# A mixture-of-experts stage whose weight rows are dealt to the partitions in neighbouring groups of 8 and 2

## Chip, cores and metric

The kernel runs on one core of one Trainium2 chip. The metric is the device time of one launch in microseconds (us). Before the change the median of 3 runs is 3272.02 us (3271.79 to 3274.97). All data are fp32.

## What is computed

One decoder layer over 1024 tokens of width 1024: a layer norm, three token mixers, another layer norm, and then a mixture of experts (MoE) with a shared expert and a per-layer embedding, and a last layer norm. The change touches the routed experts alone. Each token goes to 8 of 64 experts, and each expert computes, for its tokens x:

```python
gate, up = jnp.split(x @ w_gu, 2, axis=-1)      # w_gu (1024, 512), gate and up 256 wide each
y = (jax.nn.silu(gate) * up) @ w_down           # w_down (256, 1024)
acc[token] += weight_of_token * y
```

## The kernel before

The program is a sequence of stages with barriers between them. The last but one, the routed stage (lines 1595 to 1889), goes through the 64 experts in order of their number of tokens ("ranks", fullest first). `rank_rows(r)` gives each rank a fixed number of token rows n: 216 for ranks 0 and 1, 192 for 2 and 3, 176 for 4 to 7, 168 for 8 to 15, 152 for 16 to 23, 144 for 24 to 31, 136 for 32 to 35, and 128 for the other 28. Tokens beyond these go through a spill loop of 128 rows a turn (one turn here). Ranks 0 to 35 have two chunks of rows: A with 128 and B with the n - 128 others.

For each rank:

- SP loads the expert's `w_gu` (2 MB) and `w_down` (1 MB) into a ring of 5 buffers (lines 1645 and 1648). A buffer is loaded again as soon as the matmuls of the expert 5 ranks earlier have read it.
- POOL gathers the expert's token rows (1088 floats each) by an indirect DMA two ranks ahead (line 1661), and adds the finished rows into `acc_scratch` in HBM by an indirect DMA (line 1666). It waits for each such add to land before it issues the next one. The gathers and the adds share POOL's one queue.
- PE transposes each chunk's rows in 8 pieces of 128 columns (`transposes`, line 1711). The rows are the stationary operand and are loaded by LDWEIGHTS; the identity is the moving operand.
- PE computes gate and then up (`gate_up`, line 1718): the weights are the stationary operand, 128 columns at a time, and the transposed tokens are the moving one. Each fp32 matmul shows as two LDWEIGHTS and two MATMUL instructions, so an expert has 64 of each.
- ACT applies Silu (L1805), DVE multiplies by up (L1863), giving `hidT` with hidden unit on the partition and two halves f.
- PE computes the down projection (`down`, line 1726), with `hidT` stationary and 512 columns of `w_down` moving: 8 instructions for a chunk. ACT (L1795) and DVE (L1839) scale the two halves of the result on their way out of PSUM.

PE's order within rank r is written by hand: gate and up of r, the A transposes of r+1, down of A of r, the B transposes of r+1, down of B of r. Down of B reuses the PSUM banks of down of A, so it waits until ACT and DVE have emptied them.

Before the change, partition p of the buffer `gu` holds rows p, 128+p, 256+p, ... of `w_gu` (8 pieces of 2 KB), and partition p of `dn` holds rows p and 128+p of `w_down` (2 pieces of 4 KB).

Of the kernel before, what the change touches and what calls it, by code (L numbers as in the profile page):

```python
# [14 lines left out]
P = 128  # L15
SEQ = 1024
D = 1024
NT = SEQ // P
KD = D // P
# [5 lines left out]
FF = 256  # L25
# [44 lines left out]
def rank_rows(r):  # L70

    for last, rows in ((2, 216), (4, 192), (8, 176), (16, 168), (24, 152), (32, 144), (36, 136)):
        if r < last:
            return rows
    return P
# [69 lines left out]
def build(nc, a, out):  # L145

    ctx = ExitStack()
    with ctx:
# [14 lines left out]
        PS = ctx.enter_context(nc.psum_tensor("banks", [P, 8, 512], F32))  # L163
# [118 lines left out]
        with nc.Block() as block:  # L282
            @block.sync
            def _(sp):
                xv = a["x"][0].rearrange("(t p) d -> p t d", p=P)
                for i in range(4):
                    sp.dma_start(h[:, 2 * i:2 * i + 2, :], xv[:, 2 * i:2 * i + 2, :]).then_inc(a_x[i], 16)
                for g in range(2):
                    sp.dma_start(r_ring[g], w_cols(R_GROUPS[g], W)).then_inc(r_w[g], 16)
                sp.dma_start(bias3, row("b_in", 0, 3 * W)).then_inc(r_par, 16)  # L290
                sp.wait_ge(a_h, NT)
                sp.dma_start(h_d, h).then_inc(h_saved, 16)
# [1169 lines left out]
        with nc.Block() as block:  # L1462
# [144 lines left out]
            "gate", "xt", "xa", "xv", "g", "u", "sl", "hid", "dn", "ya", "yv", "out"))  # L1607
        (s_w, s_idx, s_in, s_gate, s_xt, s_xe, s_gu, s_sl, s_hid, s_dn, s_y, s_out) = (sem("s_" + n) for n in (
            "w", "idx", "in", "gate", "xt", "xe", "gu", "sl", "hid", "dn", "y", "out"))
        gu_v = a["exp_w_gu"].rearrange("e (k p) n -> e p k n", p=P)  # L1610
        dn_v = a["exp_w_down"].rearrange("e (f p) n -> e p f n", p=P)

        def more(r):
            return rank_rows(r) - P

        def chunks(r):

            return sum(2 if more(q) else 1 for q in range(r))
# [4 lines left out]
        def n_spills(eng):  # L1623
            return eng.value_load(spills[0:1, 0:1], min_val=1, max_val=OVB)

        def by_k(ap, n):
            return ap[:, 0:KD * n].rearrange("p (k n) -> p k n", k=KD)

        def by_f(ap, n):
            return ap[:, 0:2 * n].rearrange("p (f n) -> p f n", f=2)  # L1630
# [7 lines left out]
        with nc.Block() as block:  # L1638
# [68 lines left out]
            @block.tensor  # L1707
            def _(pe):
                def transposes(rows, n):
                    for k in range(KD):  # L1710
                        last = nc.tensor.transpose(PS[:, k // 4, (k % 4) * n:(k % 4 + 1) * n], rows[0:n, k * P:(k + 1) * P],  # L1711
                                                   ident[0:n, 0:n])
                    return last

                def gate_up(weights, x, n, bank, part):
                    for f in range(2):
                        for k in range(KD):
                            last = nc.tensor.matmul(PS[:, bank + part, f * n:(f + 1) * n],  # L1718
                                                    weights[:, k, part * FF + f * P:part * FF + (f + 1) * P],
                                                    by_k(x, n)[:, k, :], start=(k == 0), stop=(k == KD - 1))  # L1720
                    return last

                def down(weights, hid, lo, n):
                    for j in range(2):
                        for f in range(2):
                            last = nc.tensor.matmul(PS[0:n, 6 + j, :], hid[:, f, lo:lo + n], weights[:, f, j * HALF:(j + 1) * HALF],  # L1726
                                                    start=(f == 0), stop=(f == 1))
                    return last

                def rows_in(r):  # L1730
                    c = chunks(r)
                    pe.wait_ge(x_inA[r % 2], 16 * (r // 2) + 16)
                    if c:
                        pe.wait_ge(x_xa, c)
                        pe.wait_ge(x_xv, c)
                    transposes(xgA[r % 2], P).then_inc(x_xt, 1)

                def more_rows_in(r):
                    c = chunks(r)
                    pe.wait_ge(x_inB[r % 2], 16 * (r // 2) + 16)  # L1740
                    pe.wait_ge(x_xa, c + 1)
                    pe.wait_ge(x_xv, c + 1)
                    transposes(xgB[r % 2], more(r)).then_inc(x_xt, 1)

                pe.sem_inc(s_dn, 1)
                rows_in(0)
                more_rows_in(0)
                for r in range(NE):
                    n, c = rank_rows(r), chunks(r)
                    pe.wait_ge(x_wg[r % RING], 16 * (r // RING) + 16)  # L1750
                    pe.wait_ge(x_xa, chunks(r + 1))
                    pe.wait_ge(x_xv, chunks(r + 1))
                    if r >= 2:
                        pe.wait_ge(x_hid, r - 1)
                    gate_up(gu[r % RING], xT[r % 2], n, 2 + 2 * (r % 2), 0).then_inc(x_g, 1)
                    gate_up(gu[r % RING], xT[r % 2], n, 2 + 2 * (r % 2), 1).then_inc(x_u, 1)
                    if r + 1 < NE:
                        rows_in(r + 1)
                    pe.wait_ge(x_hid, r + 1)
                    pe.wait_ge(x_wd[r % RING], 16 * (r // RING) + 16)  # L1760
                    if c:
                        pe.wait_ge(x_ya, c)
                        pe.wait_ge(x_yv, c)
                    down(dn[r % RING], by_f(hidT[r % 2], n), 0, P).then_inc(x_dn, 1)
                    if r + 1 < NE and more(r + 1):
                        more_rows_in(r + 1)
                    if more(r):
                        pe.wait_ge(x_ya, c + 1)
                        pe.wait_ge(x_yv, c + 1)
                        down(dn[r % RING], by_f(hidT[r % 2], n), P, more(r)).then_inc(x_dn, 1)  # L1770

                n = n_spills(pe)
                pe.wait_ge(x_hid, NE)
                with pe.Fori(0, n) as j:
                    pe.wait_ge(s_in, 16 * j + 16)
                    transposes(xgA[0], P).then_inc(s_xt, 1)
                    pe.wait_ge(s_w, 32 * j + 32)
                    pe.wait_ge(s_xe, 2 * j + 2)
                    gate_up(gu[NE % RING], xT[0], P, 2, 0)
                    gate_up(gu[NE % RING], xT[0], P, 2, 1).then_inc(s_gu, 1)  # L1780
                    pe.wait_ge(s_hid, j + 1)
                    pe.wait_ge(s_y, 2 * j + 2)
                    down(dn[NE % RING], by_f(hidT[0], P), 0, P).then_inc(s_dn, 1)
# [201 lines left out]
```

## Time and profile before

| | |
|---|---|
| median of 3 runs | 3272.02 us (3271.79 to 3274.97) |
| time of the profiled execution | 3271.23 us |
| its span, first to last instruction | 3269.4 us |
| mean granted TensorE clock | 0.924 |
| PE busy | 2810.4 us (86% of the span) |
| PEld (weight loads) busy | 1743.6 us |
| DVE, ACT, POOL busy | 837.0, 414.2, 470.8 us |
| loads of `exp_w_gu` | 65, 2048 KB each |
| loads of `exp_w_down` | 65, 1024 KB each |

PE is TensorE's matmul side, PEld its weight-load side, which runs beside it. A matmul's time in the trace contains its way through the array, so neighbouring matmuls overlap and their rate has to be read from the distance of their starts. "granted clock" is the share of the full 2.4 GHz. The DMA share is the mean busy share of the 16 DMA engines; it can read slightly above 1.

### The profile page before, as it was taken

To read this page: it belongs to the slowest core of one execution; us is meant where nothing else is said; L and a number is where in the kernel's file an instruction comes from. 1 tells how busy PE (TensorE), PEld (TensorE's weight loads), DVE (VectorE), ACT (ScalarE), POOL (GpSimd) and SP (SyncE) were. 2 spreads that over 40 slices of the span, in tenths; PEclk is the share of its full clock that TensorE was granted. 3 is DMA by queue.
4 is the path that set the end of the run, shared out by engine and by line. 5 is a ranking of instruction groups with operands and counts; after the bars stand their busy time and mean duration, and the time that the engine had idled before them with its cause. 6 is when DMAs were issued, how large, how long until landed. Compare 5 with 4: busy or idle time off the path is not lost. (4 is left out here: it accounts for less than half of the span.)

```text
span 3269.4 us, 29359 instructions
## 1 busy us (share of the span) xinstructions
PE 2810.4 (86%) x11882; PEld 1743.6 (53%) x11882; DVE 837.0 (26%) x1526; ACT 414.2 (13%) x678; POOL 470.8 (14%) x440
## 2 busy tenths in 40 slices
PE   5999889984597669999999447979999999999991
PEld 3444445434597534444444413437676766688871
DVE  4113544624444311111113321211111111111114
ACT  1001113322221000000000000001111111111110
POOL 2000100001142000000001052002222322222221
PEclk9999998997798689999999567989999999999995
DMA  5010010000000031211210350029988888899973
GB/s 198 26 52 26 26 56 26 26 26 0 1 1 1 0 110 29 58 29 29 80 64 0 142 122 2 0 85 347 268 250 240 259 257 258 257 337 360 361 247 134
DMA packets 179165, 391.64 MB, mean 120 GB/s; under 512 B 14785, under 2 KB 53313, under 8 KB 178145
## 3 DMA queue, kind: packets, MB, share of 16 engines
q1 hardware_dynamic: 153184, 302.67, 26.7%
q0 software_dynamic: 24992, 80.21, 10.8%
q10 hardware_dynamic: 864, 7.02, 0.5%
q8 instruction: 88, 1.44, 0.2%
q14 instruction: 37, 0.30, 0.0%
HBM read 327.48 MB, written 62.39 MB: 119 GB/s over the span
## 5 line engine op out<-in xcount | busy, mean ns | idle before, releaser
L1718 PEld LDWEIGHTS banks<-arena 128*128 128x128 f32 x4160 | 533.4, 192 | 47.9 <-issue 42.6
L1718 PE MATMUL banks<-arena 128*128 128x128 f32 (+7 forms) x4160 | 542.7, 290 | 4.3 <-DMA arena<-in_exp_w_gu 3.5
L1726 PE MATMUL banks<-arena 128*128 128x512 f32 (+6 forms) x808 | 365.2, 594 | 17.4 <-DVE arena L1839 15.4
L1130 PE MATMUL banks<-arena 128*128 128x512 f32 x768 | 340.7, 596 | 16.5 <-DMA arena<-in_w_branch 13.1
L363 PE MATMUL banks<-arena 128*128 128x512 f32 x640 | 278.5, 595 | 1.9 <-PEq L368 1.0
L1666 POOL DMA_INDIRECT acc_scratch<-arena x100 | 154.4, 1544 | 700.2 <-DVE arena L1839 437.2
L1130 PEld LDWEIGHTS banks<-arena 128*128 128x128 f32 x768 | 145.2, 190 | 205.0 <-issue 205.0
L1726 PEld LDWEIGHTS banks<-arena 128*128 128x128 f32 (+6 forms) x808 | 121.9, 160 | 185.3 <-issue 162.9
L363 PEld LDWEIGHTS banks<-arena 128*128 128x128 f32 x640 | 121.2, 190 | 157.9 <-issue 157.9
L1136 PE MATMUL banks<-arena 128*128 128x512 f32 x384 | 172.7, 592 | 0.5 <-DMA arena<-y_ret_scratch 0.5
L356 PE MATMUL banks<-arena 128*128 128x512 f32 x384 | 168.6, 600 | 1.6 <-PEq L282 0.9
L1863 DVE TENSOR_TENSOR arena<-arena,banks 128x256 f32<-128x256 f32 (+7 forms) x64 | 29.4, 460 | 480.1 <-PE banks L1718 417.6
L1839 DVE TENSOR_SCALAR arena<-banks,arena 128x512 f32<-128x512 f32 x100 | 74.7, 747 | 292.7 <-PE banks L1726 292.7
L1661 POOL DMA_INDIRECT arena<-hx_scratch,arena x100 | 97.2, 972 | 250.9 <-POOLq L160 212.2
L1711 PE MATMUL banks<-arena 128*128 128x128 f32 (+6 forms) x808 | 94.6, 258 | 39.3 <-DMA arena<-hx_scratch,arena 37.9
L356 PEld LDWEIGHTS banks<-arena 128*128 128x128 f32 x384 | 73.5, 192 | 96.3 <-issue 96.3
L1136 PEld LDWEIGHTS banks<-arena 128*128 128x128 f32 x384 | 72.4, 189 | 93.2 <-issue 91.9
L412 PE MATMUL banks<-arena 128*128 128x512 f32 x256 | 118.4, 606 | 0.0
L1711 PEld LDWEIGHTS banks<-arena 128*128 128x128 f32 (+6 forms) x808 | 82.3, 142 | 67.1 <-DMA arena<-hx_scratch,arena 40.6
L1488 PE MATMUL banks<-arena 128*128 128x512 f32 x128 | 69.1, 684 | 55.2 <-issue 29.1
L1204 PE MATMUL banks<-arena 128*128 128x512 f32 x256 | 110.9, 592 | 2.0 <-PEq L1102 2.0
L1517 PE MATMUL banks<-arena 128*128 128x512 f32 x256 | 112.5, 591 | 0.0
(332 smaller groups left out, 2590.0 us busy)
## 6 DMA issues: line engine op xcount, KB each, us to landing
arena<-in_exp_w_gu SPq DMA_DIRECT2D x65, 2048.0 KB, 14.9
arena<-in_exp_w_down SPq DMA_DIRECT2D x65, 1024.0 KB, 7.8
arena<-in_w_in SPq DMA_DIRECT2D x10, 2048.0 KB, 9.1
arena<-in_w_in SPq DMA_DIRECT2D x24, 512.0 KB, 6.0
arena<-in_w_branch SPq DMA_DIRECT2D x24, 256.0 KB, 6.3
arena<-in_x SPq DMA_DIRECT2D x4, 1024.0 KB, 9.8
h_scratch<-arena SPq DMA_DIRECT2D x1, 4096.0 KB, 13.1
arena<-in_w_out SPq DMA_DIRECT2D x2, 2048.0 KB, 12.0
```

The costliest lines, as they stand in the source:

```text
L356: last = nc.tensor.matmul(PS[:, bank, :], hT[:, k, t * P:(t + 1) * P], wt[:, k, :], start=(k == 0), stop=(k == KD - 1))
L363: last = nc.tensor.matmul(PS[:, bank, :], wt[:, k, ct * P:(ct + 1) * P], hT[:, k, half * HALF:(half + 1) * HALF], start=(k == 0), stop=(k ...
L412: last = nc.tensor.matmul(PS[:, job % 2, :], ring[g % 2][:, k, (j // 2) * P:(j // 2 + 1) * P], hT[:, k, (j % 2) * HALF:(j % 2 + 1) * HALF] ...
L1130: last = nc.tensor.matmul(PS[:, b, :], wm[u][:, k, n, :], hT[:, k, hs], start=(k == 0), stop=(k == KD - 1))
L1136: last = nc.tensor.matmul(PS[:, b + 1, :], wb[u][:, k, n, :], ys[n][:, k, hs], start=(k == 0), stop=(k == CH - 1))
L1204: last = nc.tensor.matmul(PS[:, 4 + job % 4, :], mT[:, k, t * P:(t + 1) * P], wo[:, k, j * HALF:(j + 1) * HALF], start=(k == 0), stop=(k = ...
L1517: last = nc.tensor.matmul(PS[:, q % 2, :], hT[:, k, t * P:(t + 1) * P], wg[:, k, js], start=(k == 0), stop=(k == KD - 1))
L1661: nc.gpsimd.indirect_dma_start(out=rows[0:n, :], out_offset=None, in_=hx_d, in_offset=bass.IndirectOffsetOnAxis(ap=slot_i[0:n, block:block ...
L1666: nc.gpsimd.indirect_dma_start(out=acc_d, out_offset=bass.IndirectOffsetOnAxis(ap=slot_i[0:n, block:block + 1], axis=0), in_=rows[0:n, :], ...
L1711: last = nc.tensor.transpose(PS[:, k // 4, (k % 4) * n:(k % 4 + 1) * n], rows[0:n, k * P:(k + 1) * P], ident[0:n, 0:n])
L1718: last = nc.tensor.matmul(PS[:, bank + part, f * n:(f + 1) * n], weights[:, k, part * FF + f * P:part * FF + (f + 1) * P], by_k(x, n)[:, k ...
L1726: last = nc.tensor.matmul(PS[0:n, 6 + j, :], hid[:, f, lo:lo + n], weights[:, f, j * HALF:(j + 1) * HALF], start=(f == 0), stop=(f == 1))
```

## The change

The rows of each expert's matrices are dealt to the partitions in neighbouring groups. Partition p now takes rows 8p to 8p+7 of `w_gu`, one contiguous piece of 16 KB in HBM, and rows 2p and 2p+1 of `w_down`, one piece of 8 KB. The order of the contraction must match: transpose k now takes columns k, 8+k, 16+k, ... of the token rows (a step of 8 floats, 32 bytes), and half f of the hidden units is now units f, 2+f, 4+f, ..., so that `gate_up` reads its stationary operand with a step of 2 floats (8 bytes). The numbers of instructions, their shapes, the waits, the order and all other operands stay as they are.

```diff
-        gu_v = a["exp_w_gu"].rearrange("e (k p) n -> e p k n", p=P)
-        dn_v = a["exp_w_down"].rearrange("e (f p) n -> e p f n", p=P)
+        gu_v = a["exp_w_gu"].rearrange("e (p k) n -> e p k n", p=P)
+        dn_v = a["exp_w_down"].rearrange("e (p f) n -> e p f n", p=P)
...
-                        last = nc.tensor.transpose(PS[:, k // 4, (k % 4) * n:(k % 4 + 1) * n], rows[0:n, k * P:(k + 1) * P],
+                        last = nc.tensor.transpose(PS[:, k // 4, (k % 4) * n:(k % 4 + 1) * n], rows[0:n, 0:D].rearrange("s (p k) -> s k p", k=KD)[:, k, :],
                                                    ident[0:n, 0:n])
...
                             last = nc.tensor.matmul(PS[:, bank + part, f * n:(f + 1) * n],
-                                                    weights[:, k, part * FF + f * P:part * FF + (f + 1) * P],
+                                                    weights[:, k, part * FF:(part + 1) * FF].rearrange("p (c f) -> p f c", f=2)[:, f, :],
                                                     by_k(x, n)[:, k, :], start=(k == 0), stop=(k == KD - 1))
```

## Rows read from the trace of the kernel before

**Rows 1.** The page's first part: engine, busy us, share, instructions.
```profile
PE 2810.4 (86%) x11882; PEld 1743.6 (53%) x11882; DVE 837.0 (26%) x1526; ACT 414.2 (13%) x678; POOL 470.8 (14%) x440
```
**Rows 2.** Busy time by stretch of 100 us, clock, DMA share, GB/s.
```profile
2500.00:2600.00 100.00, 97.88 (x559) 70.96 (x558) 17.77 (x40) 14.41 (x28) 28.40 (x23) 1.00 0.86 248
3000.00:3100.00 100.00, 100.00 (x714) 84.37 (x713) 17.70 (x35) 14.81 (x27) 23.21 (x18) 1.00 1.04 360
```
**Rows 3.** Waits, 2200 to 3170 us: in total, times, longest; PE, then SP.
```profile
PE banks L1711 <- DMA arena<-hx_scratch,arena: 23.3, 1, 23.3
PE banks L1726 <- DVE arena L1839: 15.4, 35, 1.0
PE banks L1718 <- DMA arena<-in_exp_w_gu: 3.5, 1, 3.5
...
SPq L1648 <- PE banks L1726: 370.3, 58, 8.5
```
**Rows 4.** Timeline, 3000 to 3024 us: start, us, engine, line, count (128-row rank).
```profile
3011.24 7.31 PE L1718 MATMUL banks<-arena 128*128 128x128 f32 x64
...
3018.27 0.91 PEld L1711 LDWEIGHTS banks<-arena 128*128 128x128 f32 x8
```
**Rows 5.** Landing of the gathers, 2700:2850, then 2950:3050; of `w_gu`, 3050:3140.
```profile
DMA to landing us min/median/max: 3.9/4.6/8.4
...
DMA to landing us min/median/max: 9.4/10.0/11.0
...
DMA to landing us min/median/max: 21.2/21.2/21.2
```
**Rows 6.** DMA issues: count, KB each, median us to landing (2 KB, then 16 KB pieces).
```profile
arena<-in_w_in SPq DMA_DIRECT2D x10, 2048.0 KB, 9.1
...
y_lru_scratch<-arena SPq DMA_DIRECT2D x1, 2048.0 KB, 6.3
```
**Rows 7.** Timeline of the stage's start, 2196 to 2213 us.
```profile
2196.60 0.41 SPq L1645 DMA_DIRECT2D arena<-in_exp_w_gu  x1
...
2204.62 1.97 PE L1711 MATMUL banks<-arena 128*128 128x128 f32 x8 [23.26 <-DMA arena<-hx_scratch,arena]
...
2207.10 0.15 DVE L1851 TENSOR_SCALAR arena<-arena 88x1 f32 x1 [2.23 <-DMA arena<-hx_scratch,arena]
...
2209.43 0.47 ACT L1788 ACTIVATE arena<-banks 128x352 f32<-128x352 f32 x1 [2.21 <-PE banks L1711]
...
2212.89 14.88 PE L1718 MATMUL banks<-arena 128*128 128x216 f32 x64 [3.49 <-DMA arena<-in_exp_w_gu]
```
**Rows 8.** Groups by shape: count, busy us, mean ns, idle before (loads of L1718, L1726, L1312 last).
```profile
L1718 PEld LDWEIGHTS banks<-arena 128*128 128x128 f32 x4160 | 533.4, 192 | 47.9 <-issue 42.6 <-DMA arena<-in_exp_w_gu 3.8 <-DVE arena L1884 1.2
...
L1718 PE MATMUL banks<-arena 128*128 128x128 f32 x1856 | 214.3, 276 | 0.8 <-DVE arena L1884 0.8
...
L1711 PE MATMUL banks<-arena 128*128 128x128 f32 x520 | 69.2, 277 | 37.9 <-DMA arena<-hx_scratch,arena 37.9
...
L1726 PEld LDWEIGHTS banks<-arena 128*16 128x16 f32 x64 | 5.6, 95 | 20.0 <-issue 16.0 <-ACT arena L1795 4.0
...
L1711 PEld LDWEIGHTS banks<-arena 16*128 16x128 f32 x64 | 4.6, 138 | 6.1 <-issue 6.1
...
L1312 PEld LDWEIGHTS banks<-arena 128*128 128x128 f32 x128 | 27.4, 333 | 21.2 <-DMA arena<-in_pad_id 21.2
```
**Rows 9.** Timeline, 2440 to 2475 us (a rank with 40 B rows).
```profile
2441.14 0.57 PEld L1711 LDWEIGHTS banks<-arena 40*128 40x128 f32 x8 [0.76 <-issue]
...
2441.35 0.75 DVE L1839 TENSOR_SCALAR arena<-banks,arena 128x512 f32<-128x512 f32 x1 [2.44 <-PE banks L1726]
...
2442.24 3.60 PE L1726 MATMUL banks<-arena 128*40 128x512 f32 x8 [0.41 <-DVE arena L1839]
```
**Rows 10.** Timeline, 3000 to 3024 us: two adds of finished rows.
```profile
3001.61 1.58 POOL L1666 DMA_INDIRECT acc_scratch<-arena  x1 [8.57 <-DVE arena L1839]
...
3013.07 1.58 POOL L1666 DMA_INDIRECT acc_scratch<-arena  x1 [8.57 <-DVE arena L1839]
```

## The prediction

> **What bounds the kernel now.** I read the page's engine totals first: PE is busy 2810.4 us of 3269.4 [rows 1], so any change must take time from PE's line or fill a hole in it. The change lies in the routed stage, from about 2197 to 3217 us of the span. The busy times by stretch say what limits it: 97.88 us of 100 on PE in the ranks with two chunks and 100.00 of 100 in those with 128 rows, at granted clock 1.00, which is 2.4 GHz [rows 2]. The DMA engines look just as full (share 0.86, later 1.04), which would tempt one to call the stage bound by its loads. The waits decide: in 970 us PE waits for weights once, 3.5 us, and for gathered rows once, 23.3 us, both at the stage's start; the rest is 15.4 us in 35 pieces for DVE's emptying of PSUM [rows 3]. SP, on the other hand, waits 370.3 us for PE to free a `w_down` buffer: the loads wait for PE, not PE for the loads.
>
> In the last 28 ranks the DMA side is at its limit all the same. Gathers that land in 4.6 us before land in 10.0 there, and a weight load takes 21.2 us [rows 5]. A buffer is refilled after its rank's up matmuls and read four ranks later; a rank repeats every 11.46 us (from one add to the next, 3001.61 and 3013.07 us [rows 10]), so the load has some 46 us. The lag of 21.2 us is covered.
>
> **What faster loads are worth.** The number of pieces of a `w_gu` load falls from 1024 to 128. 2 MB in 2 KB pieces lands in 9.1 us (median of 10), 2 MB in 16 KB pieces in 6.3 us [rows 6], so a load may land up to 2.8 us sooner; the latter is a write to HBM, so below this stands no gain. In the steady ranks nothing waits for it: 0 us. What covers it is PE's own work and the ring, and what would be late next if PE were faster is the queue above.
>
> Only the start can gain. PE's chain there: gathered A rows (2204.62), gathered B rows (landed by 2207.10, as DVE's copy of their gate column shows), B transposes, copy out (2209.43, 0.47 us), gate matmuls at 2212.89 released by the first `w_gu` [rows 7]. Were the weights there, the matmuls would start at about 2209.43 + 0.5 + 0.2 = 2210.1: at most 2.8 us gained. Against that, the gathers now share the engines with 16 KB pieces. If they land 1.5 us later (they took some 8 us; a guess between 0 and the 5.1 us worked out under the second rival), the start gains 1.3 us. Both ends: 2.8 gained, 2.3 lost. I take -1.3 us.
>
> **What the strided stationary reads cost.** This is on PE, where nothing hides a slower rate, so it decides the case. First the rates as they are. A plain fp32 weight load takes 95 ns for 16 columns and 192 for 128 [rows 8]: (192 - 95)/112 = 0.87 ns a column, or 111 ns for 128. The gate and up matmuls of a 128-row rank follow each other at (7.31 - 0.28)/63 = 112 ns [rows 4]. Loads and matmuls are thus equally fast, and the load side has no reserve in these 1856 instructions [rows 8]. In the 2304 others (mean width 160 rows by the table of ranks) the matmul takes about 160/128 of 107 ns and a few ns, some 136, a reserve of 25 ns.
>
> *Gate and up, step 2.* No row of this trace shows a strided stationary operand. The ends: no change, since four bytes a column and partition are wanted as before; and half the rate, for which the nearest row is a load at 1.2 GHz, 333 ns against 192 [rows 8], or 213 ns of reading for 128 columns. At that end 1856 x (213 - 112) + 2304 x (213 - 136) = 188 + 177 = 365 us. I take 0: plain loads already read at half the pace of the transposes' loads, as the next paragraph shows, so the port evidently can deliver more than they use.
>
> *Transposes, step 8.* Eight loads of 40 x 128 take 0.57 us [rows 9]; one alone is 138 ns (the row of 16 x 128 in [rows 8]), so they follow at (570 - 139)/7 = 62 ns: this kind reads 128 columns in 62 ns, twice the plain pace. If the stride halves that, they need 111 to 124 ns. For the A chunks (520 instructions) the matmul side takes (7 intervals in 1.04 us less 0.277 us) 109 ns anyhow, and their eight loads span 0.91 us [rows 4], so half pace costs 0 to 15 ns each: 0 to 7.8 us, and 111 ns, the plain pace, gives 1 us. For the B chunks, 36 groups of 8, half pace adds 8 x 49 = 0.39 us a group, 14 us in all. But these transposes run while DVE empties the banks that the next matmuls need: the transposes begin at 2441.14, DVE ends at 2442.10, PE resumes at 2442.24 after 0.41 us of idling [rows 9], and the waits give the same 0.44 us in 35 places [rows 3]. That idle time takes the 0.39 us: 0 us. So half pace costs about 1 us, full pace 0. I take 1 us.
>
> The far end is a quarter of the pace (213 ns, the cold plain load's rate): 520 x (213 - 109) = 54 us, and per B group 8 x (213 - 62) = 1.21 us less 0.41 of cover = 0.80, times 36 = 29 us; together 83 us.
>
> The note on cachelines in the Trainium skill's "SBUF — State Buffer", section "Door 1: The DMA port swizzle", speaks against this change: SBUF is read in lines of 16 bytes, two reads of a line are wanted for full bandwidth, and each step to a new line is paid. By it step 2 in fp32 (two values a line) is free and step 8 (one value a line) is not; it gives no size. That sets the same order as my two choices, and its transposes would cost between the 1 us and the 83 us above.
>
> Nothing else moves: `down` reads the same shapes contiguously, ACT and DVE see the same tiles, SP and POOL issue the same number of DMAs in the same order.
>
> **Sum.** -1.3 (start) + 0 (loads) + 0 (gate and up) + 1 (transposes) = -0.3 us on the profiled execution's 3271.23 us (a span of 3269.4 and 1.8 us around it): 3270.9. The median of the runs is 0.8 us above that execution, so 3271.7, and I predict 3272 us.
>
> **Rivals.**
>
> 1. *The transposes' loads fall out of their cover.* For it: they read twice as fast as any other load, so they are the nearest to a limit of the port. Against it: both covers hold up to about twice the time. It decides from 112 ns a load in A groups and 113 ns in B groups. In full, at 213 ns, +83 us: 3355 us. In part, at 130 ns: 520 x 21 ns = 11 us and 36 x (8 x 68 ns - 410 ns) = 5 us, +16 us: 3288 us.
>
 Half the pieces are 8 KB ones, so +3 to 13 us is more likely than 15.1. From 11.46 us on, POOL's chain sets the pace: 28 ranks x 1.5 = 42 us, less about 14 us that the second output buffer and the present slack take up, +28 us: 3300 us. In full, 28 x 3.6 - 14 = +87 us. Against it: larger pieces also shorten the queue itself, by up to 2.8 us of each 2 MB [rows 6], and where SP's queue is empty the adds pay nothing.
>
> The Trainium skill's "DMA: Bandwidth & Descriptors", section "Queues, rings and completion order", has an engine go round the queues a packet at a time, which is this rival's first step. The growth of the gathers from 4.6 to 10.0 us once the engines are full agrees with some sharing, and doesn't say by what unit.
>
> 3. *Gate and up loads slow down*: up to +365 us, 3637 us; every ns in the 128-row ranks costs 1.9 us. Against it stands the reserve shown by the transposes' pace.
>
> 4. *The start gains more.* All DMA waits of PE are 23.3 + 3.5 = 26.8 us [rows 3], of which 8 us pass after the first load's issue; earlier rows and weights together could give 7 to 10 us: 3264 us. Against it: the A rows' path begins with POOL's issue, which the change leaves alone.
>
> That the change does not do what it says (loads still in 2 KB pieces) would leave 3272 as well.
>
> **How the numbers follow.** What a measurement of this kernel can tell from no change is about 0.2%, 6.5 us. The forecast has 0.60; rival 1 in part 0.10 and in full 0.08; rival 2 0.11; rival 3 0.05; rival 4 0.06. Rivals 1 to 3 are slower: 0.34; same 0.60; faster 0.06. The forecast's own range is 3268 to 3278. The range to hold 8 in 10 goes from 3265, where rival 4 starts to fall out, to 3302, over rival 2's milder price and rival 1 in part; left out are the full prices of rivals 1 to 3 and half of rival 4, about 0.17.
>
> **What would show it.** Loads and starts: the packet count of SP's queue falls by far (about 65 x 896 for `w_gu` alone), and the first gate matmul comes 11 to 18 us after the first load's issue (now 16.3). Gate and up: 64 matmuls of a 128-row rank in 7.3 us as now; a larger number is rival 3. Transposes: the mean of the 16 x 128 loads stays 138 ns or rises to about 190, with PE's idling ahead of the B down matmuls shrinking from 0.41 us towards 0; if it is 0 and the 8 loads of an A group take over 1 us, it is rival 1. Rival 2 would show as PE or DVE waiting for adds or gathers, and as adds released by the landing of the one before in the last 28 ranks. A stage that is shorter by more than 10 us would prove the account of PE's waits wrong.

## The result: 21 us slower

The changed kernel takes 3292.3 us (median of 8 runs, 3288.12 to 3294.24) against 3271.04 us for the kernel before beside it (8 runs). The ratio is 1.0063, 95% interval 1.0052 to 1.0074. The forecast was 3272 us, no change; the time is inside the range of 3265 to 3302, and the kernel moved the way to which the forecast gave 0.34. That it lies inside is luck: the range reached so far up for the prices of rival 1 in part and of rival 2, and neither of them occurred. The profiled execution took 3294.77 us, its span 3292.9.

Executions of the same code reach the routed stage up to several us apart (first `w_gu` load issued between 2195.6 and 2203.7 us over all the kernels here, whose code ahead of it is the same). So I compare the time from the issue of the first `w_gu` load to the end of the span: 3269.4 - 2196.60 = 1072.8 us before, 3292.9 - 2199.24 = 1093.7 us after, 20.9 us more.

The page of the changed kernel, engine totals, the packets and the queues (before: [rows 1]):

```profile
PE 2840.6 (86%) x11882; PEld 1778.0 (54%) x11882; DVE 840.3 (26%) x1526; ACT 418.2 (13%) x678; POOL 470.8 (14%) x440
...
DMA packets 112604, 391.64 MB, mean 119 GB/s; under 512 B 14784, under 2 KB 53312, under 8 KB 94944
...
q1 hardware_dynamic: 86624, 302.67, 26.0%
q0 software_dynamic: 24992, 80.21, 10.6%
```

and SP's queue (q1) on the page of the kernel before:

```profile
q1 hardware_dynamic: 153184, 302.67, 26.7%
```

The change did what it says. SP's queue moves the same 302.67 MB in 86624 packets, and before it was 153184. PE has the same number of instructions and is busy 30.2 us longer. Of these, 13.8 us lie in the transposes (108.4 against 94.6 us busy), nearly all in the B chunks, and mostly fill time in which PE waited for DVE before, so the kernel does not become 30 us slower.

Timeline of the changed kernel, a rank of 128 rows and the start of the next (before: [rows 4, 10]); columns: start, us, engine, line, count:

```profile
3001.99 7.83 PE L1718 MATMUL banks<-arena 128*128 128x128 f32 x64
...
3003.82 1.58 POOL L1666 DMA_INDIRECT acc_scratch<-arena  x1 [9.11 <-DVE arena L1839]
...
3009.54 0.97 PEld L1711 LDWEIGHTS banks<-arena 128*128 128x128 f32 x8
...
3015.81 1.58 POOL L1666 DMA_INDIRECT acc_scratch<-arena  x1 [9.10 <-DVE arena L1839]
```

The 64 gate and up matmuls take 7.83 us and not 7.31, so they follow at (7.83 - 0.285)/63 = 120 ns and not 112. The ranks repeat every 11.99 us and not 11.46: 0.53 x 28 ranks = 14.8 us. The adds are still released by DVE, so neither they nor the loads set the pace.

The groups by shape show where it stops (count, busy us, mean ns):

```profile
L1718 PEld LDWEIGHTS banks<-arena 128*128 128x128 f32 x4160 | 549.3, 198 | 44.8 <-issue 43.3 <-DVE arena L1884 1.2
L1718 PE MATMUL banks<-arena 128*128 128x128 f32 x1856 | 229.5, 285 | 0.8 <-DVE arena L1884 0.8
...
L1718 PE MATMUL banks<-arena 128*128 128x144 f32 x512 | 65.4, 287 | 0.0
...
L1718 PE MATMUL banks<-arena 128*128 128x136 f32 x256 | 31.8, 285 | 0.0
```

and two of them before:

```profile
L1718 PE MATMUL banks<-arena 128*128 128x144 f32 x512 | 65.4, 287 | 0.0
L1718 PE MATMUL banks<-arena 128*128 128x136 f32 x256 | 31.0, 281 | 0.0
```

The mean matmul of 128 columns went from 276 [rows 8] to 285 ns, that of 136 from 281 to 285, and that of 144 stayed at 287. A load with step 2 needs about 120 ns. The eight ranks with 144 columns are busy 65.4/8 = 8.18 us each, so their matmuls follow at (8.18 - 0.29)/63 = 125 ns by themselves and hide it. Those of 136 columns followed at 119 ns before and hide it nearly, those of 128 at 112 ns and do not. The 136-row ranks add 31.8 - 31.0 = 0.8 us.

Timeline of the changed kernel's start (before: [rows 7]):

```profile
2198.96 0.98 POOL L1661 DMA_INDIRECT arena<-hx_scratch,arena  x1 [210.61 <-POOLq L160]
2199.24 0.36 SPq L1645 DMA_DIRECT2D arena<-in_exp_w_gu  x1
...
2206.42 0.33 SPq L1648 DMA_DIRECT2D arena<-in_exp_w_down  x1
...
2211.12 1.97 PE L1711 MATMUL banks<-arena 128*128 128x128 f32 x8 [27.12 <-DMA arena<-hx_scratch,arena]
...
2217.40 0.15 DVE L1851 TENSOR_SCALAR arena<-arena 88x1 f32 x1 [6.03 <-DMA arena<-hx_scratch,arena]
...
2220.41 14.05 PE L1718 MATMUL banks<-arena 128*128 128x216 f32 x64 [0.71 <-DVE arena L1832]
```

Rank 0's A rows are there 12.2 us after POOL's issue of their gather, where it was 8.3; the B rows 18.4 us after it, where it was 10.8. The first gate matmul starts 21.2 us after the first load's issue, where it was 16.3, and it is released by the copy of the B rows and no longer by `w_gu`: 4.9 us lost. Together 14.8 + 0.8 + 4.9 = 20.5 of the 20.9 us.

The transposes that follow rank 0's gate and up split the time in two. Before:

```profile
2227.60 1.04 PE L1711 MATMUL banks<-arena 128*128 128x128 f32 x8
```

and in the changed kernel:

```profile
2234.30 1.05 PE L1711 MATMUL banks<-arena 128*128 128x128 f32 x8
```

From the first load's issue to there it is 31.0 us before and 35.1 after, +4.1; from there to the end of the span 1041.8 and 1058.6, +16.8. The first part grew by 4.1 and not by 4.9 since rank 0's own 64 matmuls took 14.88 us before and 14.05 after, at a mean granted clock of 0.80 and 0.85. Nothing ties that clock to an edit: over the profiles below (the two with larger steps aside) those 64 matmuls take 13.68 to 15.00 us at 0.87 to 0.79 with the old loads, and 13.89 to 14.99 us with the new `w_gu` loads.

### The profile page after: what moved, and what is told of

Read it like the earlier page. It is cut to its first block and busy times, and to the rows that moved or that the text cites. A ratio compares the mean times of both kernels' runs of the same rounds, so it can differ in the third digit from the quotient of the medians.

```text
span 3292.9 us, 29359 instructions
## 1 busy us (share of the span) xinstructions
PE 2840.6 (86%) x11882; PEld 1778.0 (54%) x11882; DVE 840.3 (26%) x1526; ACT 418.2 (13%) x678; POOL 470.8 (14%) x440
## 3 DMA queue, kind: packets, MB, share of 16 engines
q1 hardware_dynamic: 86624, 302.67, 26.0%
## 5 line engine op out<-in xcount | busy, mean ns | idle before, releaser
L1718 PEld LDWEIGHTS banks<-arena 128*128 128x128 f32 x4160 | 549.3, 198 | 44.8 <-issue 43.3
L1718 PE MATMUL banks<-arena 128*128 128x128 f32 (+7 forms) x4160 | 558.1, 294 | 1.5 <-DVE arena L1884 0.8
L1726 PE MATMUL banks<-arena 128*128 128x512 f32 (+6 forms) x808 | 364.9, 593 | 4.3 <-DVE arena L1839 1.2
L1130 PE MATMUL banks<-arena 128*128 128x512 f32 x768 | 341.1, 596 | 16.3 <-DMA arena<-in_w_branch 12.7
L1130 PEld LDWEIGHTS banks<-arena 128*128 128x128 f32 x768 | 145.4, 190 | 205.1 <-issue 205.1
L1726 PEld LDWEIGHTS banks<-arena 128*128 128x128 f32 (+6 forms) x808 | 122.0, 160 | 171.4 <-issue 162.9
L363 PEld LDWEIGHTS banks<-arena 128*128 128x128 f32 x640 | 121.0, 190 | 157.6 <-issue 157.6
L1711 PE MATMUL banks<-arena 128*128 128x128 f32 (+6 forms) x808 | 108.4, 275 | 46.8 <-DMA arena<-hx_scratch,arena 41.6
L1711 PEld LDWEIGHTS banks<-arena 128*128 128x128 f32 (+6 forms) x808 | 99.7, 194 | 74.4 <-DMA arena<-hx_scratch,arena 48.2
L356 PEld LDWEIGHTS banks<-arena 128*128 128x128 f32 x384 | 73.3, 192 | 96.0 <-issue 96.0
L1136 PEld LDWEIGHTS banks<-arena 128*128 128x128 f32 x384 | 72.5, 189 | 92.4 <-issue 91.9
```

The costliest lines, as they stand in the source:

```text
L356: last = nc.tensor.matmul(PS[:, bank, :], hT[:, k, t * P:(t + 1) * P], wt[:, k, :], start=(k == 0), stop=(k == KD - 1))
L363: last = nc.tensor.matmul(PS[:, bank, :], wt[:, k, ct * P:(ct + 1) * P], hT[:, k, half * HALF:(half + 1) * HALF], start=(k == 0), stop=(k ...
L1130: last = nc.tensor.matmul(PS[:, b, :], wm[u][:, k, n, :], hT[:, k, hs], start=(k == 0), stop=(k == KD - 1))
L1136: last = nc.tensor.matmul(PS[:, b + 1, :], wb[u][:, k, n, :], ys[n][:, k, hs], start=(k == 0), stop=(k == CH - 1))
```

## Experiments

Theory A after this reading: the strided stationary reads of gate and up cost 15 us by themselves, and large pieces of the loads delay the gathers at the start by 5. Rival B: the writes of large pieces into SBUF slow PE's reads there.

### Each part alone

```diff
 # gate_step2: the kernel before with
-   weights[:, k, part * FF + f * P:part * FF + (f + 1) * P]
+   weights[:, k, part * FF:(part + 1) * FF].rearrange("p (c f) -> p f c", f=2)[:, f, :]
```

> Only the step of 2 floats in the gate/up stationary reads is added to the kernel before; the loads stay in 2 KB and 4 KB pieces and the transposes contiguous, so the product takes other weights than the reference's (the amount of work is the same). Theory A (the strided stationary read itself is slower): a 128-row rank shows 64 matmuls in 7.83 us and adds every 11.99 us instead of 7.31 and 11.46; the start stays at 16 us from the first load's issue to the first gate matmul; total +15 us, about 3286. Rival B (the stationary reads lose to the 16 KB writes that land in the same buffers meanwhile): 7.31 us and 3271 us, no change.

Measured: 3291.32 us (5 runs) beside 3273.98 (27 runs of the kernel before, which the next three kernels are compared with too); ratio 1.0052, interval 1.0038 to 1.0066. From the first load on the span is 3286.5 - 2198.16 = 1088.3 us, +15.5. The first gate matmul comes 16.5 us after the first load's issue, as before.

```diff
 # loads_only: the kernel before with
-   gu_v = a["exp_w_gu"].rearrange("e (k p) n -> e p k n", p=P)
-   dn_v = a["exp_w_down"].rearrange("e (f p) n -> e p f n", p=P)
+   gu_v = a["exp_w_gu"].rearrange("e (p k) n -> e p k n", p=P)
+   dn_v = a["exp_w_down"].rearrange("e (p f) n -> e p f n", p=P)
```

> Only the loads are changed, to one piece of 16 KB and one of 8 KB a partition; transposes and gate/up read contiguously as before, so the product takes rows in an order that is not the reference's (same amount of work). Theory A: 7.31 us for the 64 matmuls as before, and the start alone is worse, 21 us from the first load's issue to the first gate matmul instead of 16.3: +5 us, about 3276. Rival B: 7.8 us for the 64 matmuls and +20 us, about 3291.

Measured: 3279.35 us (11 runs), ratio 1.0015 (1.0006 to 1.0024). From the first load on 3278.1 - 2200.54 = 1077.6 us, +4.8. The first gate matmul comes 20.8 us after the first load's issue.

```diff
 # transposes_step8: the kernel before with
-   rows[0:n, k * P:(k + 1) * P]
+   rows[0:n, 0:D].rearrange("s (p k) -> s k p", k=KD)[:, k, :]
```

> Only the transposes read with a step of 8 floats; weights and loads as before, so the products mix columns with the wrong rows (same amount of work). Both theories: a transpose's load takes 190 ns instead of 140, eight of an A chunk 0.97 to 1.00 us instead of 0.91 to 0.94, the idle time ahead of the B down matmuls shrinks to about 0, and the total stays within 2 us of 3271.

Measured: 3274.41 us (11 runs), ratio 1.0000 (0.9991 to 1.0009). From the first load on 3269.8 - 2198.23 = 1071.6 us, -1.2.

Timelines of two ranks of 128 rows, first gate_step2:

```profile
3007.85 7.83 PE L1718 MATMUL banks<-arena 128*128 128x128 f32 x64
...
3015.40 0.92 PEld L1711 LDWEIGHTS banks<-arena 128*128 128x128 f32 x8
```

then loads_only:

```profile
3008.20 7.31 PE L1718 MATMUL banks<-arena 128*128 128x128 f32 x64
...
3015.23 0.91 PEld L1711 LDWEIGHTS banks<-arena 128*128 128x128 f32 x8
```

The 7.83 us go with the strided read, whatever the pieces of the loads are, and the large pieces alone leave 7.31 us. Rival B is out. The three parts add up to 15.5 + 4.8 - 1.2 = 19.1 of the 20.9 us. The same split as above says where the 1.8 us are:

| us more than before | first load to the end of rank 0's gate and up | from there to the end |
|---|---|---|
| gate_step2 | -0.9 | +16.5 |
| loads_only | +4.5 | +0.3 |
| transposes_step8 | -1.1 | -0.2 |
| the changed kernel | +4.1 | +16.8 |

The second column adds up (16.6 of 16.8). In the first one gate_step2 and transposes_step8 are about 1 us short only since rank 0's 64 matmuls fell in a stretch of higher granted clock there (13.76 and 13.68 us at 0.87, before 14.88 at 0.80). That the two parts of the slowdown belong to two different edits is shown; what the transposes cost is not told from zero.

### w_down dealt as before

Gate and up need their step of 2 only because `w_down`'s rows are dealt in pairs. With the old dealing for it the stationary reads are contiguous again, and the rest of the change stands.

```diff
 # w_down_as_before: the changed kernel with
-   dn_v = a["exp_w_down"].rearrange("e (p f) n -> e p f n", p=P)
+   dn_v = a["exp_w_down"].rearrange("e (f p) n -> e p f n", p=P)
-   weights[:, k, part * FF:(part + 1) * FF].rearrange("p (c f) -> p f c", f=2)[:, f, :]
+   weights[:, k, part * FF + f * P:part * FF + (f + 1) * P]
```

> The changed kernel with w_down's rows dealt as before (4 KB pieces) and gate/up read contiguously again; w_gu still comes in 16 KB pieces and the transposes keep their step of 8. It computes the reference's function. Theory A: 7.31 us for 64 matmuls, the start worse by 4 to 5 us: about 3276, that is 15 us under the changed kernel. Rival B: most of the slowdown stays, since two thirds of the bytes still come in 16 KB pieces: 7.6 us or more for the 64 matmuls, 3284 or more.

Measured: 3275.35 us (11 runs), ratio 1.0006 (0.9997 to 1.0015), the 64 matmuls in 7.31 us. The first gate matmul comes 17.9 us after the first load's issue (2218.83 - 2200.91), so the start costs 1.6 us and not the 4 to 5 expected: with 4 KB pieces of `w_down` behind those of `w_gu`, DVE waits 3.6 us for the B rows and not 6.0. The slowdown is gone as far as these runs can tell, but nothing is gained either: 16 KB pieces of `w_gu` save nothing.

### Larger steps

```diff
 # read_step4_2: the kernel before, gate/up with step 4, transposes with step 2
+   weights[:, k, :].rearrange("p (c f) -> p f c", f=4)[:, 2 * part + f, :]
+   rows[0:n, k // 2 * 2 * P:(k // 2 + 1) * 2 * P].rearrange("s (p j) -> s j p", j=2)[:, k % 2, :]
 # read_step8_4: gate/up with step 8 (across two of the k), transposes with step 4 in the same manner
```

> The kernel before, with gate/up reading its stationary operand with a step of 4 floats (16 bytes) and the transposes with a step of 2; loads as before; the products take other columns than the reference's (same amount of work). Contiguous plain loads follow at 112 ns, with step 2 at 120; contiguous transposes' loads follow at 62 ns, with step 8 at 107. Theory L (what costs is the number of 16-byte lines that a load touches: 32 contiguous, 64 at step 2, 128 at steps 4 and 8): plain loads at step 4 are clearly slower than 120 ns, near 2 x 112 if lines were all; transposes at step 2 stay near 62 to 70 ns. Rival F (any step over 1 costs one fixed amount): plain loads at 120 ns again, transposes at 107 ns again.

> The kernel before, with gate/up reading with a step of 8 floats and the transposes with a step of 4; loads as before; the products take other columns than the reference's (same amount of work). Theory L: both as many lines as at the next smaller or larger step: plain loads as in the run with step 4, transposes at 107 ns as with step 8. Rival F: 120 and 107 ns. A third way, banks of the memory that a larger step hits more often: plain loads slower at step 8 than at step 4.

Measured (one execution each): 3718.07 and 3741.8 us, beside 3273.19 for the kernel before, so 445 and 469 us more; the prediction's far end for gate and up was 365. Timelines of read_step4_2, a 128-row rank and a B chunk of 40 rows:

```profile
3413.48 14.97 PE L1718 MATMUL banks<-arena 128*128 128x128 f32 x64
...
2405.75 1.03 PEld L1711 LDWEIGHTS banks<-arena 40*128 40x128 f32 x8 [0.76 <-issue]
```

and of read_step8_4:

```profile
3411.68 15.29 PE L1718 MATMUL banks<-arena 128*128 128x128 f32 x64
...
2408.43 1.03 PEld L1711 LDWEIGHTS banks<-arena 40*128 40x128 f32 x8 [0.76 <-issue]
```

In ns from one 128-column load to the next, worked out as in the prediction (the group's time less the mean of one, over the intervals):

| step (floats, bytes) | gate/up loads (plain) | transposes' loads (B chunk, 40 rows) |
|---|---|---|
| 1, 4 | 112 (the matmul alone is near it) | 62 |
| 2, 8 | 120 | 116 |
| 4, 16 | 231 | 117 |
| 8, 32 | 236 | 107 |

Neither theory holds for both kinds. The plain loads follow the count of 16-byte lines roughly: little at two values a line, twice the time from one value a line on. The transposes' loads lose half their pace at the first step already and then no more. Why they differ, and why step 8 is a little faster there than 2 and 4, stays open. The cacheline note in the Trainium skill's "SBUF — State Buffer", section "Door 1: The DMA port swizzle", has two reads of a line suffice for full bandwidth. The plain loads' jump between 8 and 16 bytes agrees with it; their 8 ns at step 2 and the transposes' halving at step 2 do not, nor does 231 ns at step 4 agree with the same note's count of 4 fp32 as free to stride over, and the measurement decides.

### What delays the gathers at the start

Theory T: each DMA engine serves SP's and POOL's queues in turn, a piece at a time, so a gathered row waits for one piece of weights. Rival Q: the gathers are late since SP now issues all five ranks' loads within 7.5 us, where it was held up for 13.6 us before.

```diff
 # hold_rank1: the changed kernel, in SP's loop ahead of the w_gu load
+                    if r == 1:
+                        sp.wait_ge(x_inB[0], 16)
 # hold_down0: the changed kernel, in SP's loop ahead of the w_down load
+                    if r == 0:
+                        sp.wait_ge(x_inB[0], 16)
```

> The changed kernel, with SP waiting for rank 0's B rows to have landed before it issues rank 1's loads and all later ones. Theory T (engines take pieces from the two queues in turn, so each gathered row waits for one large piece): rank 0's own loads still hold 16 large pieces an engine, enough for the 13.5 rows an engine of chunks A and B, so A rows land as late as in the changed kernel (12 us from the gather's issue to the first transpose, now 12.2) and the gate matmuls start 20 to 22 us after the first load's issue. Rival Q (the gathers are late because all five ranks' loads are issued at once): A and B rows land as in the kernel before (8.3 and 10.8 us), gate matmuls at 14 to 16 us.

> The changed kernel, with SP waiting for rank 0's B rows before it issues anything after the first w_gu load. Theory T: only 8 large pieces an engine stand against the gathers, so A rows land 10 to 12 us after their gather's issue and B rows about 3 us later instead of 6, and gate matmuls start 15 to 18 us after the first load's issue instead of 21.2. Rival Q: as in the kernel before, 14 to 16 us, with A rows at 8.3 us.

Measured (one execution each): 3294.81 and 3293.21 us. Timeline of hold_rank1 (from here on a kernel with two more lines has L1713 for L1711, L1720 for L1718, L1834 for L1832 and L1853 for L1851):

```profile
2200.24 0.98 POOL L1663 DMA_INDIRECT arena<-hx_scratch,arena  x1 [211.65 <-POOLq L160]
2200.52 0.36 SPq L1647 DMA_DIRECT2D arena<-in_exp_w_gu  x1
...
2212.24 1.97 PE L1713 MATMUL banks<-arena 128*128 128x128 f32 x8 [26.96 <-DMA arena<-hx_scratch,arena]
...
2217.15 0.15 DVE L1853 TENSOR_SCALAR arena<-arena 88x1 f32 x1 [4.66 <-DMA arena<-hx_scratch,arena]
```

and of hold_down0:

```profile
2200.37 0.36 SPq L1645 DMA_DIRECT2D arena<-in_exp_w_gu  x1
...
2211.80 1.97 PE L1713 MATMUL banks<-arena 128*128 128x128 f32 x8 [26.69 <-DMA arena<-hx_scratch,arena]
...
2214.89 0.15 DVE L1853 TENSOR_SCALAR arena<-arena 88x1 f32 x1 [2.84 <-DMA arena<-hx_scratch,arena]
...
2217.90 10.31 PE L1720 MATMUL banks<-arena 128*128 128x216 f32 x40 [0.71 <-DVE arena L1834]
```

With rank 1's loads out of the way the A rows still take 12.0 us (the gate matmuls come 19.6 us after the first load, a little under the 20 to 22 expected), and with one single `w_gu` load in flight 11.7; rival Q, which wanted 8.3, falls. The B rows follow the A rows by 3.1 us once `w_down`'s 8 KB pieces are held too (6.3 in the changed kernel, 4.9 in hold_rank1), and the gate matmuls start 17.5 us after the first load. So the size of the pieces ahead is what counts, as T has it. The totals of the two kernels hardly gain: from the first load on they take 1092.5 and 1091.0 us, where the changed kernel takes 1093.7.

That it is one piece in turn can be read from the counts of packets (packets, MB, share of the 16 engines; q0 is POOL's queue with the gathered rows of 4352 bytes, q1 SP's queue with the weights) while both queues are busy. The kernel before, 2202 to 2208 us:

```profile
q0 software_dynamic: 359, 1.23, 63.1%
q1 hardware_dynamic: 358, 0.73, 40.9%
```

The changed kernel, 2204 to 2206 us, where all of q1's packets have 16 KB:

```profile
q1 hardware_dynamic: 41, 0.67, 78.8%
q0 software_dynamic: 39, 0.17, 20.8%
```

The queues move as many packets each, 359 and 358 before and 39 and 41 after, whichever has the larger ones (77 of the 717 before are packets of a few bytes; after there are none in this stretch); neither the bytes nor the time are shared equally. Packet by packet, from the changed kernel's first row on, the two counts stay within 7 of each other over 11.5 us and some 290 packets each, on 16 engines together. The record does not name a packet's engine, so the turns are shown for the 16 together and not on one.

### A start that is better than both

Since the two queues slow each other, the cure lies in the order: rank 1's gathers are not needed before PE's transposes some 14 us into rank 0's matmuls, and take room from the first `w_gu`.

```diff
 # gathers_later: the kernel before, in POOL's first gathers
                 for r in range(2):
+                    if r == 1:
+                        pool.wait_ge(x_wg[0], 16)
                     gather(xgA[r], 2 * r, P, x_inA[r])
 # gathers_later_w_down_as_before: the same in w_down_as_before
```

> The kernel before, with POOL holding rank 1's gathers until rank 0's w_gu has landed; nothing else. It computes the reference's function. Theory T (the two queues' pieces take turns on each engine, so at the start the gathers and the first w_gu slow each other): w_gu shares the engines with 0.94 MB of gathered rows instead of 1.88 MB, so it lands sooner and the first gate matmul comes 12 to 14 us after the first load's issue instead of 16.3; A rows land as before, 8.3 us after their gather's issue. Total 2 to 4 us less than before, at the edge of what 5 rounds can tell. If turns were not taken, the start would stay at 16.3 us. A loss is possible too: rank 1's rows are issued 9 us later and must land before PE's transposes of rank 1, some 14 us after the first gate matmul.

Measured: 3269.14 us (12 runs) beside 3273.49 (23 runs), ratio 0.9983, interval 0.9974 to 0.9992. It computes the reference's function and is the one version here that is faster than the kernel before. Its start:

```profile
2195.61 0.41 SPq L1645 DMA_DIRECT2D arena<-in_exp_w_gu  x1
...
2203.86 1.97 PE L1713 MATMUL banks<-arena 128*128 128x128 f32 x8 [23.48 <-DMA arena<-hx_scratch,arena]
...
2207.80 0.96 POOL L1661 DMA_INDIRECT arena<-hx_scratch,arena  x1 [10.18 <-DMA arena<-in_exp_w_gu]
2209.01 15.00 PE L1720 MATMUL banks<-arena 128*128 128x216 f32 x64 [0.71 <-DVE arena L1834]
```

The gate matmuls start 13.4 us after the first load's issue, 2.9 us sooner; the A rows are there after 8.5 us. The interval of the ratio is 2.6 to 8.5 us of gain, so the 2.9 us fit, at its lower end; by the medians it is 4.35 us, where 2 to 4 were expected. Rank 1's rows are in time: PE goes from rank 0's gate and up to rank 1's transposes without a wait.

> The version with w_gu in 16 KB pieces, w_down as before and contiguous gate/up reads, with the same holding of rank 1's gathers. Theory T: each gathered row of rank 0 still takes turns with a 16 KB piece, so A rows land 11 to 12 us after the gather as in the other kernels with 16 KB pieces, B rows 3 to 4 us later, and the first gate matmul comes 16 to 18 us after the first load (now 17.9): no gain from holding rank 1's gathers here, since they only come behind; total as without it, 3275.

Measured: 3274.73 us (11 runs), ratio 1.0001 (0.9993 to 1.0010). Its start:

```profile
2203.70 0.36 SPq L1645 DMA_DIRECT2D arena<-in_exp_w_gu  x1
...
2212.76 0.96 POOL L1661 DMA_INDIRECT arena<-hx_scratch,arena  x1 [7.03 <-DMA arena<-in_exp_w_gu]
...
2214.12 1.97 PE L1713 MATMUL banks<-arena 128*128 128x128 f32 x8 [25.65 <-DMA arena<-hx_scratch,arena]
...
2221.06 14.99 PE L1720 MATMUL banks<-arena 128*128 128x216 f32 x64 [0.71 <-DVE arena L1834]
```

Here the 16 KB pieces bring the whole `w_gu` in 9.1 us, ahead of the A rows (10.7 us after their gather), and the matmuls wait until 17.4 us for the rows. With large pieces the load wins against the gather, and the gather was on the path.

## Why the prediction was wrong, step by step

- *PE bounds the stage and loads are covered*: right. In the changed kernel PE waits for no weights at all, loads_only leaves the steady ranks at 7.31 us, and the adds of the 128-row ranks are still released by DVE.
- *Gate and up, step 2: "I take 0"*: this is the step that failed. The term measured 8 ns a load in the 128-row ranks, 15 us of the 21. Its frame was right: the load side has no reserve at 112 ns, and each ns costs 1.9 us (8.2 x 1.86 = 15.2). The reserve of 25 ns in the wider ranks was a mean: it hid the step from 144 columns up, but the 136-row ranks paid 0.8 us. The choice of 0 between ends 365 us apart rested on the transposes' loads, which read contiguous columns at twice the pace. That a port is faster for another kind of load, reading contiguously, says nothing of a strided one. With no reserve on the engine that bounds, even 7% needed a price: rival 3, which was this mechanism, had only 0.05, and was priced at its far end and per ns, with no value between.
- *The start: -1.3 us, between 2.8 gained and 2.3 lost*: the second step that failed, wrong in sign and outside both ends, +4.9 us at the first gate matmul. A guess of 1.5 us for later gathers stood where 3.9 us (A rows) and 7.6 us (B rows) were measured. The working for it was at hand: rival 2's 5.1 us for 8 rows behind 16 KB pieces. Applied to the start it gives 5.1 us for the A rows and 5.5/8 of that, 3.5, more for the 88 B rows, 8.6 us in all where 7.6 were measured. I priced it as a rival for the last ranks and did not carry it into the start, the one place in the ranks where PE waits for gathers (the spill turn waits some 14.5 us for them in both kernels).
- *Transposes, step 8: half the pace, hidden, 1 us*: the mechanism was right, and the size is too small for these runs to tell from zero (ratio 1.0000, 0.9991 to 1.0009, with this edit alone). The loads went from 62 to 107 ns. In the changed kernel's B chunks PE goes on with down without the 0.41 us of idling [rows 9]:

```profile
2447.93 0.95 PEld L1711 LDWEIGHTS banks<-arena 40*128 40x128 f32 x8 [0.76 <-issue]
...
2448.15 0.75 DVE L1839 TENSOR_SCALAR arena<-banks,arena 128x512 f32<-128x512 f32 x1 [2.43 <-PE banks L1726]
...
2449.04 3.60 PE L1726 MATMUL banks<-arena 128*40 128x512 f32 x8
```

  From the B transposes to the B down matmuls it is 1.10 us in both kernels. The waits for DVE's emptying fall from 15.4 us in 35 places [rows 3] to 1.2 in 2.
- *Rival 2 in the last ranks*: did not occur. Its arithmetic came near for a single gather at the start (5.1 us against 3.9), but in the 128-row ranks the adds landed within the 11.99 us. One of its signs did show, in the ranks with two chunks and off the path: DVE and ACT wait for an add to land in 7 places each, where before they never did, and PE's waits ahead of its down projections are 1.4 us in all.

```profile
DVE arena L1839 <- DMA acc_scratch<-arena: 23.8, 7, 3.4
```

- *Rival 1*: did not occur, as the cover held.

## What to carry to other kernels

Before an operand of the bounding engine is read with a step, find whether that engine's rate is set by the operand's own read or by its other side: here the same step of 2 was free beside 144-column matmuls and cost 7% beside 128-column ones, and the step of 8 of the transposes cost nothing that can be measured, since in the B chunks PE was waiting anyway and in the A chunks the matmuls set the pace. A load that is already hidden is worth nothing faster, and larger pieces can delay a transfer in small pieces on another queue that is on the path; ask which of the two the first instruction waits for. A layout change is best split: here one part of it carried most of the cost, and no part brought a gain.

## What the runs showed of the hardware that I had not expected

- A plain fp32 weight load of 128 columns follows the next at 112 ns contiguous, 120 ns with 8 bytes from column to column, and 231 to 236 ns with 16 and 32 bytes. A transpose's load goes from 62 ns to between 107 and 117 ns with steps of 8, 16 and 32 bytes.
- While SP's and POOL's queues were both busy, they moved one packet for one packet: 358 and 359 with 2 KB beside 4.25 KB, 41 and 39 with 16 KB beside 4.25 KB.
- Beside 16 KB pieces of weights a gather of 128 rows took 10.7 to 12.2 us at the stage's start where it took 8.3 to 8.6 beside 2 KB pieces, though a single load was in flight in one of the cases. In return 2 MB of weights landed in some 9.1 us beside two gathers, where 2 KB pieces took 12.2 (gathers_later).
- With few pieces SP no longer stalls in issuing: at the stage's start one `w_down` issue took 13.59 us before and none over 0.5 us after. That moved the end of no kernel here.
